# A DiT backbone layer on eight cores: three tiles of the first LayerNorm are handed on by halves and by other engines, and two weight tiles are rounded behind them

**Profile.** How to read it: one execution, slowest core, us unless ns; L and a number is a source line. 1 busy time by engine, 2 the same in 40 slices (tenths; PEclk the granted TensorE clock), 3 DMA queues, 4 the chain that set the end, 5 groups by cost and what they waited for, 6 DMA issues and landing times.

```text
span 613.4 us, 8537 instructions; the slowest of 8 cores (604.8 to 613.4 us)
## 1 busy us (share of the span) xinstructions
PE 556.2 (91%) x3118; PEld 494.8 (81%) x3118; DVE 482.3 (79%) x913; ACT 319.5 (52%) x518; POOL 316.9 (52%) x203
## 2 busy tenths in 40 slices
PE   5679999999997998789599399999999999999992
PEld 3259789968997898787477199999999999999981
DVE  0642799999878899999897758867777687676876
ACT  2132656249787987697921734444445444444441
POOL 0025689917584144115002685665765666657465
PEclk9998999979998999898799789999999999999996
DMA  8989995212231345352838223444344443543321
GB/s 237 333 272 294 316 264 187 107 36 105 105 137 37 105 139 170 104 173 69 282 130 289 69 93 115 137 156 152 110 167 137 139 146 129 167 143 118 123 103 69
DMA packets 23482, 94.53 MB, mean 154 GB/s; under 512 B 2704, under 2 KB 2832, under 8 KB 21136
## 3 DMA queue, kind: packets, MB, share of 16 engines
q1 hardware_dynamic: 22432, 90.31, 45.2%
q10 hardware_dynamic: 1008, 3.67, 1.8%
HBM read 92.92 MB, written 1.05 MB: 153 GB/s over the span
## 4 chain that ended last, share of the span: by engine, by line
PE 56%; DVE 23%; ACT 8%; DMA 6%; issue 3%; POOL 2%; SPq 1%; POOLq 0%; DVEq 0%; ACTq 0%
PE ps L560 42%; PE ps L788 8%; DMA work<-w_ada 4%; DVE work L1578 4%; DVE work L1243 4%; PE ps L685 3%; DVE work L1286 3%; DMA work<-w_up 2%; DVE work L1276 2%; ACT work L915 2%; PE ps L614 2%; DVE work L1272 2%; ACT work L908 2%; DVE work L1435 1%; POOL ring L1653 1%
## 5 line engine op out<-in xcount | busy, mean ns | idle before, releaser
L1653 POOL TENSOR_TENSOR ring<-work,ring 128x1024 fp32r<-128x1024 f32 x82 | 196.7, 2411 | 215.4 <-ACT ring L845 149.9
L560 PE MATMUL ps<-x,ring 128*128 128x384 f32 (+1 forms) x1344 | 248.1, 344 | 6.3 <-POOL ring L1653 3.4
L560 PEld LDWEIGHTS ps<-x,ring 128*128 128x128 f32 x1344 | 241.8, 192 | 13.4 <-issue 8.0
L1578 DVE SCALAR_TENSOR_TENSOR work<-ps,work 128x252 f32<-128x252 f32 (+1 forms) x352 | 167.2, 480 | 56.8 <-ACT work L1089 46.4
L560 PE MATMUL ps<-x,keep 128*128 128x260 f32 (+2 forms) x864 | 117.3, 297 | 7.8 <-DVE work L1243 7.1
L560 PEld LDWEIGHTS ps<-x,keep 128*128 128x128 f32 x864 | 114.3, 195 | 9.9 <-issue 8.8
L845 ACT ACTIVATE ring<-work 128x1024 fp32r<-128x1024 f32 x82 | 86.2, 1052 | 37.0 <-DMA work<-w_mix 15.5
L1674 POOL TENSOR_SCALAR work<-work,mod 128x260 f32<-128x260 f32 x64 | 58.1, 922 | 55.9 <-DMA work<-x_slot 55.9
L1089 ACT ACTIVATE work<-ps,work 128x256 f32<-128x256 f32 x44 | 24.9, 566 | 79.9 <-PE ps L560 79.9
L1230 DVE SCALAR_TENSOR_TENSOR work<-ps,pars,work 128x384 f32<-128x384 f32 x100 | 55.2, 608 | 0.8
L788 PE MATMUL ps<-ring,x 128*128 128x512 f32 x216 | 52.6, 392 | 0.0
(11 more groups left out here) (179 smaller groups left out, 536.6 us busy)
## 6 DMA issues: line engine op xcount, KB each, us to landing
work<-w_up SPq DMA_DIRECT2D x44, 512.0 KB, 4.2
work<-w_ada SPq DMA_DIRECT2D x32, 512.0 KB, 9.1
work<-w_mix SPq DMA_DIRECT2D x24, 512.0 KB, 7.8
work<-w_down SPq DMA_DIRECT2D x22, 512.0 KB, 3.3
work<-x_slot SPq DMA_DIRECT2D x8, 1040.0 KB, 6.6
work<-w_ada SPq DMA_DIRECT2D x8, 1024.0 KB, 19.2
work<-gate ACTq DMA_DIRECT2D x7, 512.0 KB, 3.8
work<-rows SPq DMA_DIRECT2D x2, 1024.0 KB, 7.3
```

The lines of the kernel that those rows point to most:

```text
L560: mm = pe.matmul(dst, w[:, a, k * P:(k + 1) * P], x[:, b, k, lo:lo + n], start=k == 0 and i == 0, stop=k == KT - 1 and i == 2)
L1578: v.scalar_tensor_tensor(out=part, in0=z_of(p, s)[:, dr:dr + OWN // GRID_W, at:at + w], scalar=tap_w[:, p, s, k:k + 1], in1=part, op0=ALU. ...
L1653: g.tensor_tensor(hi[:, 1], land[LAND_OF[i]], hi[:, 0].bitcast(F32), ALU.subtract)\
```

**Old kernel.**

| | us |
|---|---|
| median of 3 runs | 615.83 |
| lowest and highest | 614.01, 616.39 |
| the profiled execution, its time | 615.33 |
| its span on the slowest core | 613.4 |
| spans of the eight cores | 604.8 to 613.4 |
| busy over the span: TensorE, VectorE, ScalarE, GpSimd | 556.2, 482.3, 319.5, 316.9 |
| TensorE's mean granted clock by core | 0.936 to 0.959 |

**Task.**

```python
def _layer_norm(x, g, b):
    mu = jnp.mean(xf, axis=-1, keepdims=True)
    var = jnp.mean(jnp.square(xf - mu), axis=-1, keepdims=True)
    y = (xf - mu) * lax.rsqrt(var + LN_EPS) * g + b

def _modulate(h, shift, scale):
    return h * (1.0 + scale) + shift

def _conv_ffn(h, rows, cols, w_up, dw_w, dw_b, w_down):
    z = h @ w_up
    z = _dwconv2d(z.reshape(bsz, rows, cols, -1), dw_w, dw_b).reshape(bsz, t, -1)
    u, g = jnp.split(z, 2, axis=-1)
    return (u * jax.nn.gelu(g)) @ w_down

    x = _layer_norm(DEEPNORM_ALPHA * x + g1 * mix_lat, ln1_g[l], ln1_b[l])
    ffn_lat = _conv_ffn(_modulate(x, sh2, sc2), rows, GRID_W, ffn_up[l], ffn_dw[l], ffn_dw_b[l], ffn_down[l])
    x = _layer_norm(DEEPNORM_ALPHA * x + g2 * ffn_lat, ln2_g[l], ln2_b[l])
```

**Change tried.** ScalarE rounds the third and fourth up-projection tile (`high`) behind all of its work on the norm, instead of between the halo tile's hat and its way out of PSUM; GpSimd's `low` of the two moves behind the halo's and the middle tile's split. The last tile's normalisation moves from ScalarE (one instruction of 1024 columns) to VectorE (two of 512), and its transposes start on each half. The middle tile leaves PSUM on ScalarE alone, and its split moves from VectorE to ScalarE (high) and GpSimd (low), by halves of four k-blocks. Of the last tile's eight k-blocks ScalarE takes six out of PSUM and VectorE two, and the first four go to banks 2 and 3 and the others to bank 0. GpSimd's affine on the own tokens (`x1_step`) still stands behind the last split and now also behind the two `low`s. The semaphores of the halo's steps are merged into one (`halo_step`), and `middle_hi` and `middle_lo` are new; that part is left out below.

```diff
--- before.py
+++ after.py
...
@@ -345,11 +345,18 @@
         OUT_TILES = (2, 0, 1)
         CONV_TILES = (1, 2, 0)
         OUT_BANK = {2: 4, 0: 6, 1: 2}
-        GATE_BANK, TURN_BANK = 0, (0, 6, 2)
+        GATE_BANK, TURN_BANK = 0, (0, 6)
         LAST_NORM = 3
+
+        def turned_at(o, k):
+
+            bank, at = (((2, 2, 3, 3) + (0,) * 4)[k], (0, 1, 0, 1, 0, 1, 2, 3)[k]) if o == 2 \
+                else (TURN_BANK[o] + k // 4, k % 4)
+            return ps[:, bank, at * P:(at + 1) * P]
 
         N_LATE = 4
         halves = (slice(0, HALF), slice(HALF, D))
+        k_halves = (slice(0, KT // 2), slice(KT // 2, KT))
 
         def used(t):
 
@@ -751,10 +758,12 @@
             spread_row(0, GATE_BANK)
 
             def turn(o):
-                pe.wait_ge(ln_hat, o + 1)
                 for k in range(KT):
-                    mm = pe.transpose(ps[:, TURN_BANK[o] + k // 4, k % 4 * P:(k % 4 + 1) * P],
-                                      x_tile[:, OUT_TILES[o], k * P:(k + 1) * P], ident)
+                    if k % 4 == 0:
+                        pe.wait_ge(ln_hat, o + 1 + (k // 4 if o == 2 else 0))
+                    if o == 2 and k == 4:
+                        pe.wait_ge(h2_affine, KT)
+                    mm = pe.transpose(turned_at(o, k), x_tile[:, OUT_TILES[o], k * P:(k + 1) * P], ident)
                     if k % 4 == 3:
                         mm.then_inc(turned, 1)
 
@@ -802,8 +811,9 @@
 
             def own_half(k):
                 if p == 0 and k % (KT // 2) == 0:
-                    pe.wait_ge(halo_lo, 1)
-                    pe.wait_ge(h2_lo, 2 + k // (KT // 2))
+                    pe.wait_ge(halo_step, 4)
+                    pe.wait_ge(middle_lo, 1 + k // (KT // 2))
+                    pe.wait_ge(h2_lo, 1 + k // (KT // 2))
 
             for kind, p in FFN_ORDER:
                 if kind == W_DOWN:
@@ -1058,7 +1068,7 @@
 
                 for k in ks:
                     a.wait_ge(turned, 2 * o + k // 4 + 1)
-                    a.activation(h2f[o][:, k, :], ps[:, TURN_BANK[o] + k // 4, k % 4 * P:(k % 4 + 1) * P], ACT.Identity,
+                    a.activation(h2f[o][:, k, :], turned_at(o, k), ACT.Identity,
                                  scale=h2_scale[:, k:k + 1], bias=h2_bias[:, k:k + 1]).then_inc(h2_affine, 1)
 
             first = AT[(W_UP, NP)]
@@ -1066,16 +1076,27 @@
                 high(first + i)
             std(0)
             hat(0, x_tile[:, OUT_TILES[0], :])
-            for i in range(2, 4):
-                high(first + i)
             turn_out(0, range(KT // 2))
             std(1)
             turn_out(0, range(KT // 2, KT))
             hat(1, x_tile[:, OUT_TILES[1], :])
+
+            def middle_high(half):
+                a.wait_ge(h2_affine, KT + KT // 2 * (half + 1))
+                hi = pieces(h2[:, 0])[1][:, k_halves[half], OUT_TILES[1] * P:(OUT_TILES[1] + 1) * P]
+                a.activation(hi, h2f[1][:, k_halves[half]], ACT.Copy).then_inc(middle_hi, 1)
+
+            turn_out(1, range(2))
             std(2)
-            turn_out(1, range(KT // 2))
-            hat(2, x_tile[:, OUT_TILES[2], :])
-            turn_out(2, range(KT // 2))
+            turn_out(1, range(2, KT // 2))
+            a.wait_ge(out_mm, 4)
+            middle_high(0)
+            turn_out(1, range(KT // 2, KT))
+            turn_out(2, range(2))
+            middle_high(1)
+            turn_out(2, range(KT // 2, KT))
+            for i in range(2, 4):
+                high(first + i)
             gate_rows_copy(1, OUT_BANK[2])
             a.wait_ge(bias2_in, 16)
             a.activation(gate_bias, gate_bias, ACT.Copy, scale=1.0 / ALPHA).then_inc(bias_scaled, 1)
@@ -1507,33 +1528,27 @@
                 ln(v.tensor_scalar(t, moments[:, o, 1:2], EPS1, r, ALU.add, ALU.mult))
                 ln(v.tensor_scalar(t, t, -0.5, r, ALU.mult, ALU.mult))
                 ln(v.tensor_scalar(rstd, t, 1.5, r, ALU.add, ALU.mult))
+                if o == 2:
+                    return
                 v.tensor_scalar(shift, moments[:, o, 0:1], rstd, -1.0, ALU.mult, ALU.mult).then_inc(ln_scaled, 1)
 
-            def turn_half(o):
-                for k in range(KT // 2, KT):
-                    v.wait_ge(turned, 2 * (o + 1))
-                    v.tensor_scalar(h2f[o][:, k, :], ps[:, TURN_BANK[o] + k // 4, k % 4 * P:(k % 4 + 1) * P],
-                                    h2_scale[:, k:k + 1], h2_bias[:, k:k + 1], ALU.mult, ALU.add)\
-                     .then_inc(h2_turned, 1)
-
-            def h2_split(o, tt):
-                v.wait_ge(h2_affine, KT + KT // 2)
-                v.wait_ge(h2_turned, KT // 2)
-                hi, lo = (pieces(h2[:, i])[1][:, :, tt * P:(tt + 1) * P] for i in range(2))
-                v.tensor_copy(hi, h2f[o]).then_inc(h2_hi, 1)
-                v.wait_ge(h2_hi, 1)
-                v.tensor_tensor(lo, h2f[o], hi.bitcast(F32), ALU.subtract).then_inc(h2_lo, 1)
-
-            def last_split(o, tt, half):
-                ks = slice(half * KT // 2, (half + 1) * KT // 2)
-                if half:
-                    v.wait_ge(h2_turned, KT)
-                else:
-                    v.wait_ge(h2_affine, 2 * KT)
-                src = h2f[o][:, ks]
-                hi, lo = (pieces(h2[:, i])[1][:, ks, tt * P:(tt + 1) * P] for i in range(2))
+            def last_hat(half):
+                x = x_tile[:, OUT_TILES[2], halves[half]]
+                v.tensor_scalar(x, x, moments[:, 2, 0:1], norm[:, 2, 3:4], ALU.subtract, ALU.mult).then_inc(ln_hat, 1)
+
+            def turn_part(k):
+                v.wait_ge(turned, 5)
+                v.tensor_scalar(h2f[2][:, k, :], turned_at(2, k), h2_scale[:, k:k + 1], h2_bias[:, k:k + 1],
+                                ALU.mult, ALU.add).then_inc(h2_turned, 1)
+
+            def last_split(half):
+                tt = OUT_TILES[2]
+                v.wait_ge(h2_affine, 2 * KT + (2 + KT // 2 if half else 2))
+                v.wait_ge(h2_turned, 2)
+                src = h2f[2][:, k_halves[half]]
+                hi, lo = (pieces(h2[:, i])[1][:, k_halves[half], tt * P:(tt + 1) * P] for i in range(2))
                 v.tensor_copy(hi, src).then_inc(h2_hi, 1)
-                v.wait_ge(h2_hi, o + half)
+                v.wait_ge(h2_hi, 1 + half)
                 v.tensor_tensor(lo, src, hi.bitcast(F32), ALU.subtract).then_inc(h2_lo, 1)
 
             v.wait_ge(tok_in, 16)
@@ -1546,11 +1561,13 @@
             last_residual_half(1)
             v.bn_aggr(moments[:, 2, :], stats[:, 0]).then_inc(ln_moments, 1)
             scales(2)
-            turn_half(1)
-            h2_split(1, OUT_TILES[1])
-            turn_half(2)
             for half in range(2):
-                last_split(2, OUT_TILES[2], half)
+                v.wait_ge(ln_hat, 2 + half)
+                last_hat(half)
+            for k in (2, 3):
+                turn_part(k)
+            for half in range(2):
+                last_split(half)
 
 
             v.wait_ge(taps_in, 16)
@@ -1707,24 +1724,31 @@
 
             g.wait_ge(rg_lo, 2 * GT)
             first = AT[(W_UP, NP)]
-            for i in range(4):
+            for i in range(2):
                 low(first + i)
             halo = h2f[0]
             g.wait_ge(h2_affine, KT)
             for i, real in enumerate((real_l[:, PAD:], real_r[:, 0:HALO])):
                 t = halo[:, :, i * HALO:(i + 1) * HALO]
-                g.tensor_tensor(t, t, real.unsqueeze(1).broadcast_to([P, KT, HALO]), ALU.mult).then_inc(h2_masked, 1)
+                g.tensor_tensor(t, t, real.unsqueeze(1).broadcast_to([P, KT, HALO]), ALU.mult).then_inc(halo_step, 1)
             halo = halo.rearrange("p k (r t) -> p k r t", t=HALO)
             hi, lo = (pieces(h2[:, i])[0] for i in range(2))
-            g.wait_ge(h2_masked, 2)
+            g.wait_ge(halo_step, 2)
             g.wait_ge(out_mm, 4)
-            g.tensor_copy(hi, halo).then_inc(halo_hi, 1)
-            g.wait_ge(halo_hi, 1)
-            g.tensor_tensor(lo, halo, hi.bitcast(F32), ALU.subtract).then_inc(halo_lo, 1)
+            g.tensor_copy(hi, halo).then_inc(halo_step, 1)
+            g.wait_ge(halo_step, 3)
+            g.tensor_tensor(lo, halo, hi.bitcast(F32), ALU.subtract).then_inc(halo_step, 1)
+            for half in range(2):
+                hi, lo = (pieces(h2[:, i])[1][:, k_halves[half], OUT_TILES[1] * P:(OUT_TILES[1] + 1) * P]
+                          for i in range(2))
+                g.wait_ge(middle_hi, half + 1)
+                g.tensor_tensor(lo, h2f[1][:, k_halves[half]], hi.bitcast(F32), ALU.subtract).then_inc(middle_lo, 1)
+            for i in range(2, 4):
+                low(first + i)
             g.wait_ge(ln1_in, 16)
-            g.wait_ge(h2_lo, 3)
+            g.wait_ge(h2_lo, 2)
             for tt in range(2):
-                g.wait_ge(ln_hat, tt + 2)
+                g.wait_ge(ln_hat, 2 if tt == 0 else 4)
                 g.tensor_tensor(x1_own[:, tt, :], x_tile[:, tt, :], ln_rows[:, 0, :], ALU.mult).then_inc(x1_step, 1)
```

(8 more changed lines are left out.)

**Outcome.** The edit saved 0.86% of the run time.

| | before | after |
|---|---|---|
| median, us | 615.86 (4 runs) | 610.11 (4 runs) |
| lowest and highest | 614.01, 616.39 | 608.92, 611.47 |
| profiled execution: time, slowest span | 615.33, 613.4 | 610.19, 608.4 |
| spans of the eight cores | 604.8 to 613.4 | 604.8 to 608.4 |

The ratio is 0.9914 with a 95% interval of 0.9901 to 0.9927: about 5.3 us faster. Some executions of the kernel before and of every experiment, 12 to 24 us longer and with a lower granted clock on the cores of one die, are left out of all ratios and readings here.

A forecast was written before the change was run, and what follows sets the result against it. A DMA wait in ScalarE's row holds up the norm and so TensorE's FFN start; behind it TensorE is nearly always busy. 615.8 - 6.0 (earlier start) + 0.5 (sharing) - 1.0 (clock) = 609.3 us, range 606.0 to 612.6.

The forecast's parts named there:

- The middle tile's transposes follow the row products at once: TensorE before the FFN: middle scale at 336.9, hat ends near 339.2, transposes start at 340.1 instead of 343.45 us.
- The start of the FFN at 347 instead of 353.13: First up-projection on TensorE: ScalarE's row from 340.8 ends near 347.6, so it starts near 347, 6 us earlier.
- The first half of the last split: End of the norm, ahead of the up-projection: ready at 346.7 us, letting the up-projection start near 347.
- Sharing between VectorE and GpSimd: In the norm: VectorE sharing time with GpSimd may take back 0.5 us of the gain.
- The last hat on VectorE by halves: Last tile's normalisation: halves end near 343.5 and 344.0 us, where the one hat ended at 348.2.
- TensorE's clock: First 48 up-projection matmuls, 11.0 us against 8.3: shorter idle ahead may return about 0.4 times 2.7, counted as 1.0 us.
- the last tile's residual: In the norm, ahead of the last scale and hat: the last residual ends near 341 us, the scale near 343.
- GpSimd's later work: Moved products end near 353.5, affine starts there instead of 354.18; fifth weight tile ready at 365, needed at 367.5 us.
- the way to a slower kernel: Landing buffers free some 11 us later, third tile pair late, TensorE idles 7 us or more: 617 us; slower 0.03.

**Why the forecast held, and where its terms were off.**

**The main cause.** The kernel became 5.3 us faster because ScalarE no longer waits for the DMA of two weight tiles in the middle of the norm, and GpSimd no longer forms their low parts there. The time from TensorE's last row product to the first up-projection matmul is called the stretch. With the old kernel's instructions otherwise left alone, ScalarE's two roundings moved behind its work on the norm and GpSimd's two low parts behind the halo's split, the stretch fell on core 3 from 13.0 us to 9.6, and the ratio was 0.9953 (0.9935 to 0.9972), some 2.9 us. With everything else of the change kept and only these instructions put back in the old place, the ratio was 0.9999 (0.9977 to 1.0022): no gain. The wait is read from the chain of before, in which a weight's DMA ends at 338.17 us and releases ScalarE's rounding at 338.19; GpSimd's share is smaller: its halo product, late behind the low parts, met VectorE's product for the last residual, which took 1.61 us and, with the order alone, 0.69. The two were always moved together, so their shares are read from the traces and not from a run of each. In the profiled execution the wait was worth most on three cores (0, 3 and 4) where the weights landed latest, and those were the slowest of the eight, so they set the time; the forecast read this from the chain of one of them.

**The second part.** The other 1.9 us (9.6 to 7.7) came with the rest of the change, and only in the new order. The last hat has no share in it: put back on ScalarE it gave a stretch of 7.58 us on every core. What earned the 1.9 us stays open. It can be the middle tile's exit and split on ScalarE and GpSimd by halves, with the last tile's pieces shared out anew. But with the order alone GpSimd's moved low parts started just ahead of VectorE's low part of the last tile, which took 2.7 to 2.8 us instead of 0.69 and held up the FFN; in the kernel after they start at 348.24 us on core 3, behind the FFN's start at 347.50. These 2.0 us are as much as the whole second part, so the order alone, with the low parts one step later, may have given as much (an estimate; no run tried it).

**The middle tile's transposes follow the row products at once.** Forecast 340.1 instead of 343.45 us; measured 339.75, where the row products end. Right.

**The start of the FFN at 347 instead of 353.13.** Measured 347.50 on the same core. The first half of the last split was forecast ready at 346.7 and was ready at 347.35, for the reason of the next point.

**Sharing between VectorE and GpSimd, forecast at 0.5 us.** Mis-sized: it costs at least 1.2. With GpSimd's low part of the middle tile cut to a quarter, the same two halves of the hat on VectorE took 1.19 to 1.36 us over the cores (before the cut 2.01 to 2.19), VectorE's first low part 0.69 (1.64 to 1.79), and the stretch was 6.5 to 6.8 us (7.7 to 8.0). What decides is who starts first: where VectorE's low part started 0.10 us ahead of GpSimd's it took 0.69 us and GpSimd's grew from 1.26 to 1.74; where GpSimd's stood 0.16 us ahead, VectorE's took 1.65. The Trainium skill, page "SBUF — State Buffer", section "Who interferes with whom", says that a VectorE instruction with two SBUF inputs contends with a GpSimd instruction that reads SBUF, that the contention is an exclusive lock, and that issue order decides which of the two blocks. The trace agrees: GpSimd's 1.26 us from 345.54 end at 346.80, VectorE's low part from 345.70 ends at 347.35, that is 0.55 after it, near the 0.69 that it needs alone.

**The last hat on VectorE by halves, forecast to end at 343.5 and 344.0 us.** This step failed as a source of gain. The halves ended at 343.04 and 344.50; the second took 1.44 us against 0.56 for the first, beside GpSimd's middle low part from 342.93 on. The hat as one instruction of 1.23 us on ScalarE gave a stretch of 7.58 us instead of 7.7 to 8.0, so the move saved nothing.

**TensorE's clock, forecast to give back 1.0 us of 2.7.** Mis-sized as well. Little came, 0.66 us on core 3 and 0.2 in the median of the cores: the first 48 up-projection matmuls took 10.1 to 11.1 us over the eight cores before (median 10.7) and 9.9 to 11.2 after (median 10.4). The windows of core 3 before, with the first 48 matmuls and the next 8.3 us (window, length, busy times of TensorE, its weight loads, VectorE, ScalarE, GpSimd, granted clock, DMA):

```profile
353.10:364.10 11.00, 10.97 (x49) 11.00 (x50) 4.06 (x9) 1.52 (x2) 9.92 (x5) 0.76 0.27 95
365.90:374.20 8.30, 8.30 (x50) 8.30 (x49) 7.71 (x16) 3.40 (x6) 4.84 (x2) 1.00 0.39 126
```

and of the same core after:

```profile
347.50:357.90 10.40, 10.40 (x49) 10.37 (x50) 4.12 (x9) 5.07 (x7) 9.66 (x5) 0.82 0.32 103
359.60:367.90 8.30, 8.30 (x50) 8.30 (x48) 7.72 (x16) 3.42 (x6) 8.30 (x5) 1.00 0.45 167
```

A granted share of 0.76 or 0.82 is a mix of the two levels, 1.2 and 2.4 GHz; the last 7.7 us ahead of the FFN, with about 3 us of TensorE work in them, still left it at the lower level at the start: granted 0.50 from 345.7 to 349.5 us. This term is 0.3 to 0.8 us of the 0.8 between 609.3 and the measured 610.1. The start itself, 347.0 and 0.5 for sharing, came out at 347.50, in part by luck: the 0.7 too little charged for sharing was offset by steps that ended earlier than forecast, the last tile's residual (339.7 instead of about 341) and its scale (342.44 instead of about 343).

**GpSimd's later work.** The affine was forecast to start at 353.5 us instead of 354.18 and the fifth weight tile to be ready at 365 us; the way to a slower kernel was a gap of 7 us or more on TensorE, because the weights' landing buffers come free later. The affine started at 352.98, the fifth tile was ready at 364.8, ahead of its first matmul at about 367.9, and the time behind the first 48 matmuls was 249.3 to 249.6 us on every core before and after: no gap.

**What to carry to other kernels.**

An instruction that waits for a DMA should not stand in an engine's row ahead of work that is on the critical path, even if the data usually lands in time: read the wait on each core, since the core where it lands last sets the time. When work is moved between VectorE and GpSimd, lay the two rows side by side and see which instruction starts first, and charge the loser with the rest of the winner's instruction. When an instruction is moved out of the way, see what it lands on in its new place: the moved low parts cost the last split 2.0 us until they started later. A redistribution that was tuned together with an order should be tried without it: here 1.9 us came with the order and nothing without, and even the 1.9 may be had by a later place for the low parts.

**What the runs showed of the hardware that was not expected.**

An offset of 0.2 us or less in the start decides costs of up to 2 us. VectorE's low part of 128x512 took 0.69 us alone or started first, 1.65 us when GpSimd's 1.26 us product had started 0.16 us ahead of it, and 2.72 us when the first of two products of 128x1024 had started 0.19 us ahead of it; the rounding copy of 128x512 that followed took 2.58 instead of 0.41 us.
